# RMS norm sums taken with tokens on partitions, root and reciprocal on 128x4, scale spread by identity products

## Chip, core and metric

One core of a Trainium2 chip runs the whole program in one launch. The metric is device time in microseconds; smaller is better. The numbers below are from three timed runs and one profiled execution of the kernel before.

## The reference

The program takes one sequence of 512 tokens of width 1024 through three layers, all in float32. Layer 1 is an RWKV-7 time mix and a gated convolution FFN, layer 2 is latent attention (MLA) and the same kind of FFN, layer 3 is a pooled branch, a windowed attention and a gated FFN. What matters here is that every layer normalises before and after its parts, thirteen times in all:

```python
def rmsnorm(x, g):
    xf = x.astype(jnp.float32)
    y = xf * lax.rsqrt(jnp.mean(xf * xf, axis=-1, keepdims=True) + NORM_EPS)
    return (y * g.astype(jnp.float32)).astype(x.dtype)

    h = rmsnorm(x, norm_g[layer, 0])                       # layers 1 and 2
    x = x + rmsnorm(m, norm_g[layer, 1])
    f = conv_ffn(rmsnorm(x, norm_g[layer, 2]), ...)
    x = x + rmsnorm(f, norm_g[layer, 3])
```

The latent attention has two more (c_kv and c_q) and one on its input, and the third layer has one before its mixing, one before its FFN and one at the end.

## The kernel before

Activations lie transposed: channels on the 128 partitions, the 512 tokens along the free axis, so a vector of 1024 channels is eight tiles of 128x512. A dense product (`dense`, L1586) goes unit by unit; a unit is one tile of 128 output channels and takes, for each of its input tiles, three matmuls of 128x512 at L1601 (high weights with high activations, low with high, high with low). Four slots of weights and PSUM banks 0 to 3 turn over between units. Weights come by DMA; ACT makes the high part (L513) and DVE the low part (L930) two units ahead. `over_units` (L176) runs the units of a phase in a loop on each engine, with a first round of four taken out of the loop where `peel` is 1.

A norm is a chain over three engines:

- ACT squares a tile (`square`, L519) into one of two buffers `sq`.
- PE adds over channels (`sum_squares`, L1615; the matmul is L1620): a 128x128 matrix of ones stands in the array, the squared tile of 512 columns is moved through it, and bank 7 then holds the sum of every token, the same in all 128 partitions. A float32 matmul shows in the trace as two loads and two passes.
- ACT takes the root of sum / n + eps over the whole bank (L526, 128x512), and DVE its reciprocal (`root`, L936, 128x512) into `rstd`.
- DVE multiplies with `rstd`: in `residual` (L951, then the addition L954), `normed` (L965), for `hp` (L1027), in the gate and activation steps of the FFNs (L1307 to L1324), and at the end (L1580).

The thirteen norms and their tiles are n_mix 8, n_wo 8, n_f0 8, n_f0out 8, n_mla 8, n_ckv 2, n_cq 3, n_ow 8, n_f1 8, n_f1out 8, n_in 8, n_f2 8 and n_final 8; 93 tiles. They differ in where PE takes their sums:

- n_wo, n_f0out, n_ow, n_f1out, n_f2 and n_final are norms of a product's output (`norm_of`): the sum of a tile stands behind the next unit, and that of the last tile behind the last unit (L1606 to L1613).
- n_f0 and n_f1 are taken in unit 0 of the FFN's first product f0gu0 or f1gu0 (`norm_in`): the sum of a tile stands ahead of the three matmuls with that tile (L1596). The FFN multiplies with unscaled inputs there and applies `rstd` to its outputs, so that units can begin before `rstd` is there.
- n_mix, n_mla and n_in are taken by themselves, ahead of the product that needs them (L1625); n_ckv likewise, ahead of qd, whose operand doesn't depend on it.
- n_cq is taken between the four token blocks of `values(0)` (L1900).

The order on each engine is written out by hand, and semaphores (`sq_ready`, `sum_ready`, `std_ready`, `rstd_ready`, ...) tie the engines together. TensorE's clock has two levels, 1.2 and 2.4 GHz; the profile gives it as a share, 0.50 and 1.00.

Of the kernel before, what the change touches and what calls it, by code (L numbers as in the profile page):

```python
# [154 lines left out]
for _name, (_, _n) in NORMED_AT.items():  # L155
    SCALED_AT[_name] = _first
    _first += 0 if _name in LATE_NORM else _n

RESID_AT = {"w_o": 0, "f0": 8, "o_w": 16, "f1": 24}
# [57 lines left out]
def build(nc, dram, out_d):  # L217
    with ExitStack() as ctx:
# [44 lines left out]
        def vec(name, j, rows=slice(0, P)):  # L263
            return column(vecs, VEC[name][0], j, rows)
# [77 lines left out]
        def signals(text):  # L342
            return [ctx.enter_context(nc.semaphore(n)) for n in text.split()]
# [3 lines left out]
            for n in ("w_loaded", "w_high", "w_split", "unit_done", "bank_free"))  # L347
        (const_loaded, x_loaded, x_back, sq_ready, sq_used, sum_ready, std_ready, rstd_ready, omu_ready) = signals(
            "const_loaded x_loaded x_back sq_ready sq_used sum_ready std_ready rstd_ready omu_ready")
        (resid_tmp, x_ready, normed_tmp, normed_high, normed_low, h_ready, out_ready, out_stored) = signals(  # L350
# [39 lines left out]
        def half_blocks(ap, lv, odd):  # L390


            pairs = ap.rearrange("p (b two s) -> p b two s", two=2, s=2 ** lv)
            return pairs[:, :, odd, :]

        def fixed_wait(eng):
# [111 lines left out]
        def _(act):  # L508
# [12 lines left out]
            def root_mean(name):  # L521
                i, first, n = NORM_AT[name]
                act.wait_ge(sum_ready, i + 1)
                if i:
                    act.wait_ge(rstd_ready, i)
                act.activation(std[:, :], bank[7][:, :], ACT.Sqrt, scale=1.0 / (n * P),  # L526
                               bias=const("eps")).then_inc(std_ready, 1)
# [83 lines left out]
            act.wait_ge(h_ready, DT + 1)  # L611
            act.wait_ge(omu_ready, 1)
            mix_tiles("r")
# [311 lines left out]
        def _(dve):  # L925
            def low(name, i, r, c):
# [4 lines left out]
                                  ALU.subtract).then_inc(w_split[r], 1)  # L931

            def root(name):
                i = NORM_AT[name][0]
                dve.wait_ge(std_ready, i + 1)
                dve.reciprocal(rstd[:, :], std[:, :]).then_inc(rstd_ready, 1)  # L936
                dve.wait_ge(rstd_ready, i + 1)

# [8 lines left out]
            def residual(name, gain, tag=None):  # L947

                for j in range(DT):
                    k = RESID_AT[name] + j  # L950
                    dve.scalar_tensor_tensor(tmp[j % 2][:, :], m[:, j, :], vec(gain[0], gain[1] + j), rstd[:, :],  # L951
                                             ALU.mult, ALU.mult).then_inc(resid_tmp, 1)
                    dve.wait_ge(resid_tmp, k + 1)
                    dve.tensor_tensor(x[:, j, :], x[:, j, :], tmp[j % 2][:, :], ALU.add).then_inc(x_ready, 1)  # L954
                    if tag and j:
                        gained_low(tag, j - 1)
                if tag:
                    gained_low(tag, DT - 1)

            def normed(name, src, gain, dst):  # L960

                first, n = NORMED_AT[name]

                def scale(j):
                    dve.scalar_tensor_tensor(tmp[j % 2][:, :], src(j), vec(gain[0], gain[1] + j), rstd[:, :],  # L965
                                             ALU.mult, ALU.mult).then_inc(normed_tmp, 1)
                if first:
                    dve.wait_ge(normed_low, first)
                scale(0)
                for j in range(n):  # L970
                    if j + 1 < n:
                        if j >= 1:
                            dve.wait_ge(normed_low, first + j)
                        scale(j + 1)
                    dve.wait_ge(normed_high, first + j + 1)
                    dve.tensor_tensor(dst[1][:, j, :], tmp[j % 2][:, :], dst[0][:, j, :].bitcast(F32),
                                      ALU.subtract).then_inc(normed_low, 1)
# [45 lines left out]
            mu0 = VEC["mu"][0]  # L1023
            dve.tensor_scalar(omu[:, :], vecs[:, mu0:mu0 + 48], -1.0, 1.0, ALU.mult, ALU.add).then_inc(omu_ready, 1)
            root("n_mix")
            for j in range(DT):
                dve.scalar_tensor_tensor(hp[:, j, 1:T + 1], x[:, j, :], vec("norm_g", j), rstd[:, :],  # L1027
                                         ALU.mult, ALU.mult).then_inc(h_ready, 1)
# [268 lines left out]
            def ffn(tag):  # L1297
                for p, kt in enumerate(PARTS):
                    hidden = HIDDEN_AT[tag] + sum(PARTS[:p])

                    def gate_up(i, r, c):
                        h = 2 * i + (hidden + r // 2)
                        if r % 2 == 0:
                            dve.wait_ge(unit_done[r], c + 1)
                            if tag == "f2":
                                dve.wait_ge(gate_act, h)
                                dve.tensor_tensor(gconv[:, :], bank[r][:, :], rstd[:, :], ALU.mult)\  # L1307
                                    .then_inc(bank_free[r], 1)
                                return
                            ft = 2 * i + (sum(PARTS[:p]) + r // 2)  # L1310
                            base = VEC["conv"][0] + (0 if tag == "f0" else FT * 4)
                            dve.wait_ge(conv_done, h)
                            dve.tensor_tensor(gpad[:, 2:T + 2], bank[r][:, :], rstd[:, :], ALU.mult)\  # L1313
                                .then_inc(bank_free[r], 1)
# [7 lines left out]
                        else:  # L1322
                            dve.wait_ge(gate_act, h + 1)
                            dve.tensor_tensor(gact[0][:, :], gact[0][:, :], rstd[:, :], ALU.mult).then_inc(act_scaled, 1)  # L1324
                            dve.wait_ge(unit_done[r], c + 1)
# [27 lines left out]
            dve.memset(gpad[:, 0:2], 0.0).then_inc(zeroed, 1)  # L1353
            dve.wait_ge(zeroed, 2)
            ffn("f0")
# [112 lines left out]
            dve.memset(gpad[:, 0:2], 0.0).then_inc(zeroed, 1)  # L1468
            dve.wait_ge(zeroed, 3)
            ffn("f1")  # L1470
# [9 lines left out]
            wait_evacuated(dve, "in")  # L1480
            dve.wait_ge(zeroed, 5)
            wins = 0
# [96 lines left out]
            for j in range(DT):  # L1579
                dve.scalar_tensor_tensor(x[:, j, :], x[:, j, :], vec("norm_final", j), rstd[:, :],  # L1580
                                         ALU.mult, ALU.mult).then_inc(out_ready, 1)
# [3 lines left out]
        def _(pe):  # L1585
            def dense(name, operand, ready=None, then=None, norm_of=None, norm_in=None):  # L1586

                def body(i, r, c):  # L1590
# [13 lines left out]
                    if then is not None:  # L1604
                        then(i, r)
                    if norm_of is not None and SLOTS * i + r:  # L1606
                        sum_squares(norm_of, SLOTS * i + r - 1)
                if norm_of is None:
                    over_units(pe, name, body, peel=int(norm_in is not None))
                else:  # L1610
                    for u in range(UNITS[name]):
                        body(u // SLOTS, u % SLOTS, START[name][u % SLOTS] + u // SLOTS)
                    sum_squares(norm_of, UNITS[name] - 1)  # L1613

            def sum_squares(name, j):  # L1615
                i, first, n = NORM_AT[name]
                if i and j == 0:
                    pe.wait_ge(std_ready, i)
                pe.wait_ge(sq_ready, first + j + 1)
                mm = pe.matmul(bank[7][:, :], const("ones"), sq[(first + j) % 2][:, :], start=(j == 0),  # L1620
                               stop=(j == n - 1))
                mm.then_inc(sum_ready if j == n - 1 else sq_used, 1)

            def norm(name):
# [6 lines left out]
            pe.wait_ge(const_loaded, 32)  # L1631
            norm("n_mix")
            for phase in ("r", "k"):
                q, _, src = MIXES[phase]
                dense(phase, lambda r: opnd[src], lambda r, k: pe.wait_ge(mix_low, q * DT + k + 1))
# [227 lines left out]
            def ffn(tag):  # L1863
                for p, kt in enumerate(PARTS):
                    hidden = HIDDEN_AT[tag] + sum(PARTS[:p])
                    dense(f"{tag}gu{p}", lambda r: opnd["a"], normed(tag),
                          norm_in={"f0": "n_f0", "f1": "n_f1"}.get(tag) if p == 0 else None)

# [7 lines left out]
            ffn("f0")  # L1876
            norm("n_mla")
            dense("kvd", lambda r: opnd["a"], normed("kv"))
            norm("n_ckv")
            dense("qd", lambda r: opnd["b"], normed("q"))  # L1880

            def values(n):
# [4 lines left out]
                for e, tok in enumerate(V_ORDER):  # L1887
# [11 lines left out]
                    if n == 0 and e < 3:  # L1899
                        sum_squares("n_cq", e)  # L1900

            values(0)
# [89 lines left out]
            ffn("f1")  # L1992
            norm("n_in")
            dense("in", lambda r: opnd["a"], normed("in"))
            pe.wait_ge(pool_loaded, 16)
# [195 lines left out]
```

## Time and profile before

| | before |
|---|---|
| timed runs | 2460.6, 2457.75, 2460.69 us; median 2460.6 |
| profiled execution | 2461.67 us, of which 2459.9 us are the span from the first to the last instruction |
| mean granted clock of TensorE | 0.949 |
| PE busy | 2260.1 us, 92% of the span |
| DVE busy | 1315.0 us, 53% |
| ACT busy | 947.1 us, 39% |
| sums of squares, L1620 | 186 passes on PE, 104.6 us busy, 662 ns each |
| reciprocals of the norms, L936 | 13 on DVE, 43.6 us busy, 3353 ns each |

PE is the engine that is busy nearly always, so its idle stretches and its work decide the time; ends of matmuls are modelled, and passes overlap in the records. Idle time of DVE and ACT costs nothing unless PE waits for it.

### The profile page before, as it was taken

The page shows a single profiled execution, that of the slowest core. Times are in us where ns is not written, and L with a number is a line of the kernel's source. Part 1 is how long each engine was busy: PE and PEld are TensorE (multiplying, and loading weights), DVE is VectorE, ACT ScalarE, POOL GpSimd, SP SyncE. Part 2 cuts the span into 40 slices and gives each one's busy share as a digit, 9 for nine tenths or more (in the row PEclk, how much of TensorE's full clock was granted, in tenths as well). Part 3 has the DMA queues.
Part 4 walks back from the last instruction along what each step waited for, and adds up shares of the span by engine and source line. Part 5 has one row for each costly group of instructions (what it writes and reads, how often), then busy time and mean ns, then how long its engine had stood idle before and what let it go on. Part 6 is the DMA issues. An engine that isn't in the chain of part 4 may idle for free.

```text
span 2459.9 us, 37782 instructions
## 1 busy us (share of the span) xinstructions
PE 2260.1 (92%) x14874; PEld 1738.1 (71%) x14874; DVE 1315.0 (53%) x2058; ACT 947.1 (39%) x1508; POOL 60.5 (2%) x84
## 2 busy tenths in 40 slices
PE   5989999987899999789998999997877999999997
PEld 3846666675688888467776888884644887888885
DVE  5566777753664645655627646456355334434343
ACT  4563433423542323346645423233244433322222
POOL 0001111110000000000000000000000000000000
PEclk8989999978999999899999999998866999999999
DMA  3300000004132332111211322321100332332321
GB/s 123 102 21 23 17 23 15 6 3 148 58 104 94 101 95 86 35 52 32 64 61 57 106 94 94 94 88 55 68 0 4 98 102 80 108 95 94 103 86 60
DMA packets 53024, 168.80 MB, mean 69 GB/s; under 512 B 6920, under 2 KB 11144, under 8 KB 52768
## 3 DMA queue, kind: packets, MB, share of 16 engines
q1 hardware_dynamic: 52896, 167.00, 21.5%
q8 instruction: 91, 1.49, 0.3%
q14 instruction: 37, 0.30, 0.0%
HBM read 164.88 MB, written 2.10 MB: 68 GB/s over the span
## 4 chain that ended last, share of the span: by engine, by line
PE 82%; DVE 13%; ACT 2%; issue 2%; DMA 0%; SPq 0%; DVEq 0%; ACTq 0%
PE bank L1601 61%; PE bank L1620 2%; PE bank L1670 2%; PE bank L1919 2%; PE bank L2024 1%; PE bank L1753 1%; DVE rstd L936 1%; PE bank L1956 1%; PE bank L1938 1%; PE bank L1734 1%; PE bank L2016 1%; DVE rw_k_inv L1080 1%; PE bank L2038 1%; PE bank L1779 1%; DVE x L954 1%
## 5 line engine op out<-in xcount | busy, mean ns | idle before, releaser
L1601 PE MATMUL bank<-a_hi,w_hi 128*128 128x512 f32 x1488 | 598.3, 402 | 40.1 <-DVE w_lo L930 20.1
L1601 PE MATMUL bank<-a_hi,w_lo 128*128 128x512 f32 x1488 | 583.6, 392 | 0.0
L1601 PE MATMUL bank<-a_lo,w_hi 128*128 128x512 f32 x1488 | 583.3, 392 | 0.0
L930 DVE TENSOR_TENSOR w_lo<-w_raw,w_hi 128x1024 fp32r<-128x1024 f32 (+3 forms) x322 | 361.5, 1124 | 300.4 <-ACT w_hi L513 294.7
L513 ACT ACTIVATE w_hi<-w_raw 128x1024 fp32r<-128x1024 f32 (+3 forms) x322 | 310.6, 970 | 183.6 <-PE bank L1601 179.6
L1601 PEld LDWEIGHTS bank<-a_hi,w_hi 128*128 128x128 f32 x1488 | 281.9, 189 | 119.6 <-issue 38.1
L1601 PEld LDWEIGHTS bank<-a_hi,w_lo 128*128 128x128 f32 x1488 | 282.2, 190 | 63.4 <-issue 6.8
L1601 PEld LDWEIGHTS bank<-a_lo,w_hi 128*128 128x128 f32 x1488 | 282.0, 190 | 59.4
L1601 PE MATMUL bank<-b_hi,w_hi 128*128 128x512 f32 x640 | 260.5, 407 | 20.4 <-DVE b_lo L988 19.9
L1601 PE MATMUL bank<-b_lo,w_hi 128*128 128x512 f32 x640 | 251.1, 392 | 0.0
L1601 PE MATMUL bank<-b_hi,w_lo 128*128 128x512 f32 x640 | 251.1, 392 | 0.0
L1601 PEld LDWEIGHTS bank<-b_hi,w_hi 128*128 128x128 f32 x640 | 121.0, 189 | 56.3 <-issue 24.0
L1620 PE MATMUL bank<-sq,consts 128*128 128x512 f32 x186 | 104.6, 662 | 46.2 <-ACT sq L519 46.0
L1601 PEld LDWEIGHTS bank<-b_hi,w_lo 128*128 128x128 f32 x640 | 121.5, 190 | 28.5 <-issue 4.6
L1601 PEld LDWEIGHTS bank<-b_lo,w_hi 128*128 128x128 f32 x640 | 121.1, 189 | 25.6
L761 ACT ACTIVATE b_hi<-tmp 128x512 f32 (+1 forms) x66 | 41.7, 632 | 172.2 <-DVE tmp L1328 172.2
L752 ACT ACTIVATE gconv<-gpad,vecs 128x512 f32<-128x512 f32 x44 | 35.9, 817 | 184.0 <-DVE gpad L1313 184.0
L1620 PEld LDWEIGHTS bank<-sq,consts 128*128 128x128 f32 x186 | 36.4, 208 | 77.9 <-issue 49.4
L1332 DVE TENSOR_TENSOR b_lo<-tmp,b_hi 128x512 f32 (+1 forms) x66 | 45.7, 692 | 57.1 <-ACT b_hi L761 57.1
L1670 PE MATMUL bank<-v_mix,v_raw 128*128 128x512 f32 (+1 forms) x164 | 75.4, 557 | 0.0
L936 DVE RECIPROCAL rstd<-std 128x512 f32<-128x512 f32 x13 | 43.6, 3353 | 56.2 <-ACT std L526 56.2
L504 POOL TENSOR_TENSOR rw_off<-rw_ab,consts 128x256 f32<-128x256 f32 x80 | 60.3, 768 | 471.4 <-DVE rw_ab L1144 352.4
(296 smaller groups left out, 2892.8 us busy)
## 6 DMA issues: line engine op xcount, KB each, us to landing
w_raw<-in_f0gu SPq DMA_DIRECT2D x44, 512.0 KB, 3.5
w_raw<-in_f1gu SPq DMA_DIRECT2D x44, 512.0 KB, 3.5
w_raw<-in_f2gu SPq DMA_DIRECT2D x44, 512.0 KB, 3.5
w_raw<-in_f0dn SPq DMA_DIRECT2D x16, 512.0 KB, 3.5
w_raw<-in_f1dn SPq DMA_DIRECT2D x16, 512.0 KB, 3.5
w_raw<-in_mix SPq DMA_DIRECT2D x16, 512.0 KB, 3.6
w_raw<-in_f2dn SPq DMA_DIRECT2D x16, 512.0 KB, 3.5
w_raw<-in_in SPq DMA_DIRECT2D x10, 512.0 KB, 3.4
```

What stands on the lines that cost most here:

```text
L504: pool.tensor_tensor(off[p][:, :, :], ab[p][:, :, :], mask, ALU.mult).then_inc(off_ready, 1)
L513: act.activation(w_hi[r][:, 0:n, :], raw[r][:, 0:n, :], ACT.Copy).then_inc(w_high[r], 1)
L752: act.activation(gconv[:, :], gpad[:, 2:T + 2], ACT.Identity, scale=column(vecs, base + 2, 4 * ft), bias=column(vecs, base + 3, 4 * ft))\
L761: act.activation(tile(opnd["b"][0], 2 * i + r // 2), tmp[(r // 2) % 2][:, :], ACT.Copy)\
L930: dve.tensor_tensor(w_lo[r][:, 0:n, :], raw[r][:, 0:n, :], w_hi[r][:, 0:n, :].bitcast(F32), ALU.subtract).then_inc(w_split[r], 1)
L936: dve.reciprocal(rstd[:, :], std[:, :]).then_inc(rstd_ready, 1)
L954: dve.tensor_tensor(x[:, j, :], x[:, j, :], tmp[j % 2][:, :], ALU.add).then_inc(x_ready, 1)
L1332: dve.tensor_tensor(tile(opnd["b"][1], t), tmp[par][:, :], tile(opnd["b"][0], t).bitcast(F32), ALU.subtract).then_inc(bank_free[r], 1)
L1601: mm = pe.matmul(bank[r][:, :], w[r][:, k, :], a[:, k, :], start=(k == 0 and n == 0), stop=(k == kt - 1 and n == 2))
L1620: mm = pe.matmul(bank[7][:, :], const("ones"), sq[(first + j) % 2][:, :], start=(j == 0), stop=(j == n - 1))
L1670: mm = pe.matmul(bank[V_BANK][:, lo:hi], v_raw[q % 2][:, k, :], v_mix[:, k, lo:hi], start=(k == 0 and lo == 0), stop=(k == DT - 1), skip_g ...
L1919: mm = pe.matmul(bank[u % 2][:, :], w[r][:, k, :], a[:, k, :], start=(k == 0 and n == 0), stop=(k == HEAD_TILES[u % 3] - 1 and n == 2))
```

## The change

A squared tile is now the stationary side of the sum: four matmuls, one for each block of 128 tokens, each with the 128x128 block of squares in the array and one column of ones moved through it. They put the sums of the block's tokens into one column of bank 7, with tokens on partitions, so that bank 7 holds 128x4 at the end. Root and reciprocal work on 128x4. Then PE brings the result back to all partitions (`spread`): four matmuls, each with one column of the reciprocals, broadcast to 128 columns, as the stationary side, and the identity moved through it; they write 128x512 into bank 5 or 6, in turn from norm to norm. DVE's multiplications read that bank in place of `rstd`; for n_f0, n_f1 and n_f2 a copy to `rstd` in SBUF comes first.

PE issues the spread right behind the sums for n_mix, n_mla, n_in and the norms of outputs (n_f2 apart); behind unit 0 of f0gu0, f1gu0 and f2gu0 for n_f0, n_f1 and n_f2, for which f2gu0's first round is taken out of the loop as well; behind unit 0 of qd for n_ckv; and behind the fourth token block of `values(0)` for n_cq. The signal `omu_ready` is merged into `zeroed`, whose counts move by one, and the one that became free is `rstd_spread`.

```diff
+SPREAD_AT, _first = {}, 0
+for _name in NORM_AT:
+    SPREAD_AT[_name] = _first + 1
+    _first += 1 + int(_name in ("n_f0", "n_f1", "n_f2"))
...
+        std_tok, rstd_tok = std[:, 0:TT], std[:, 8:8 + TT]
+
+        def spread_bank(name):
+            return 5 + NORM_AT[name][0] % 2
...
-                act.activation(std[:, :], bank[7][:, :], ACT.Sqrt, scale=1.0 / (n * P),
+                act.activation(std_tok, bank[7][:, 0:TT], ACT.Sqrt, scale=1.0 / (n * P),
                                bias=const("eps")).then_inc(std_ready, 1)
...
             def root(name):
                 i = NORM_AT[name][0]
                 dve.wait_ge(std_ready, i + 1)
-                dve.reciprocal(rstd[:, :], std[:, :]).then_inc(rstd_ready, 1)
-                dve.wait_ge(rstd_ready, i + 1)
+                dve.reciprocal(rstd_tok, std_tok).then_inc(rstd_ready, 1)
+                dve.wait_ge(rstd_spread, SPREAD_AT[name])
+                scale_by[0] = bank[spread_bank(name)]
+                if name in ("n_f0", "n_f1", "n_f2"):
+                    dve.tensor_copy(rstd[:, :], scale_by[0][:, :]).then_inc(rstd_spread, 1)
+                    dve.wait_ge(rstd_spread, SPREAD_AT[name] + 1)
+                    scale_by[0] = rstd
...
-                    dve.scalar_tensor_tensor(tmp[j % 2][:, :], m[:, j, :], vec(gain[0], gain[1] + j), rstd[:, :],
+                    dve.scalar_tensor_tensor(tmp[j % 2][:, :], m[:, j, :], vec(gain[0], gain[1] + j), scale_by[0][:, :],
                                              ALU.mult, ALU.mult).then_inc(resid_tmp, 1)
...
                     mm.then_inc(unit_done[r], 1)
                     if then is not None:
                         then(i, r)
+                    if spread_in is not None and isinstance(i, int) and i == 0 and r == 0:
+                        spread(spread_in)
...
                     sum_squares(norm_of, UNITS[name] - 1)
+                    if norm_of != "n_f2":
+                        spread(norm_of)
...
-                mm = pe.matmul(bank[7][:, :], const("ones"), sq[(first + j) % 2][:, :], start=(j == 0),
-                               stop=(j == n - 1))
+                for b in range(TT):
+                    mm = pe.matmul(bank[7][:, b:b + 1], sq[(first + j) % 2][:, b * P:(b + 1) * P], const("ones", hi=1),
+                                   start=(j == 0 and b == 0), stop=(j == n - 1), skip_group_check=True)
                 mm.then_inc(sum_ready if j == n - 1 else sq_used, 1)
+
+            def spread(name):
+
+                pe.wait_ge(rstd_ready, NORM_AT[name][0] + 1)
+                for b in range(TT):
+                    mm = pe.matmul(bank[spread_bank(name)][:, b * P:(b + 1) * P],
+                                   rstd_tok[:, b:b + 1].broadcast_to([P, P]), const("ident"), start=True, stop=True)
+                mm.then_inc(rstd_spread, 1)
...
             norm("n_mix")
+            spread("n_mix")
...
-            dense("qd", lambda r: opnd["b"], normed("q"))
+            dense("qd", lambda r: opnd["b"], normed("q"), spread_in="n_ckv")
...
                     if n == 0 and e < 3:
                         sum_squares("n_cq", e)
+                    elif n == 0:
+                        spread("n_cq")
```

## Rows read from the trace of the kernel before

**Rows 1.** The page, part 4: the chain that ended last, by engine.

```profile
PE 82%; DVE 13%; ACT 2%; issue 2%; DMA 0%; SPq 0%; DVEq 0%; ACTq 0%
```

**Rows 2.** Groups by line and shape, DVE and ACT: busy us, mean ns.

```profile
L936 DVE RECIPROCAL rstd<-std 128x512 f32<-128x512 f32 x13 | 43.6, 3353 | 56.2 <-ACT std L526 56.2
...
L951 DVE SCALAR_TENSOR_TENSOR tmp<-m,vecs,rstd 128x512 f32<-128x512 f32 x32 | 23.9, 746 | 0.1
...
L1521 DVE SCALAR_TENSOR_TENSOR s<-late,consts,bank 128x384 f32<-128x384 f32 x16 | 9.8, 611 | 5.7 <-PE bank L2016 5.7
...
L1538 DVE RECIPROCAL stat<-stat 128x1 f32<-128x1 f32 x32 | 5.2, 164 | 1.1
...
L894 ACT ACTIVATE stat<-vecs,stat 128x1 f32 x32 | 8.9, 278 | 0.0
```

**Rows 3.** The chain from the end of w_o into f0gu0: start us, us, what.

```profile
590.26 0.86 PE bank L1620 x2
...
616.50 5.50 PE bank L1601 x24
...
623.34 1.14 PE bank L1620 x2
...
625.22 3.36 DVE rstd L936
...
631.50 2.05 PE bank L1620 x2
633.55 1.28 PE bank L1601 x3
```

**Rows 4.** The whole chain, longest pieces: start us, us, what.

```profile
646.32 329.85 PE bank L1601 x1455
```

**Rows 5.** Timelines of seven stretches: start us, us, engine, line, operation, count.

```profile
14.47 0.50 PEld L1620 LDWEIGHTS bank<-sq,consts 128*128 128x128 f32 x2 [14.47 <-issue]
...
15.49 0.34 PEld L1620 LDWEIGHTS bank<-sq,consts 128*128 128x128 f32 x1 [0.52 <-issue]
...
24.45 0.69 ACT L526 ACTIVATE std<-bank,consts 128x512 f32<-128x512 f32 x1
...
623.34 0.30 PEld L1620 LDWEIGHTS bank<-sq,consts 128*128 128x128 f32 x2 [1.32 <-ACT sq L519]
...
1015.26 0.50 PEld L1620 LDWEIGHTS bank<-sq,consts 128*128 128x128 f32 x2 [7.42 <-issue]
...
1016.59 0.29 PEld L1620 LDWEIGHTS bank<-sq,consts 128*128 128x128 f32 x1 [0.82 <-ACT sq L519]
...
1024.24 0.63 ACT L519 ACTIVATE sq<-x 128x512 f32<-128x512 f32 x1 [0.76 <-DVE x L954]
...
1026.08 0.69 ACT L526 ACTIVATE std<-bank,consts 128x512 f32<-128x512 f32 x1 [1.22 <-PE bank L1620]
...
1088.53 3.35 DVE L936 RECIPROCAL rstd<-std 128x512 f32<-128x512 f32 x1 [10.23 <-ACT std L526]
...
1088.77 0.40 PE L1895 MATMUL bank<-w_hi,ckv_lo 128*128 128x512 f32 x1
...
1243.52 1.86 PEld L1956 LDWEIGHTS bank<-v_all,prob_t 128*128 128x128 f32 x16
```

**Rows 6.** Stretches: length, busy us (count) of PE, PEld, DVE, ACT, POOL; granted clock, DMA.

```profile
524.40:534.60 10.20, 9.76 (x170) 9.29 (x171) 5.40 (x15) 1.74 (x5) 2.85 (x5) 0.50 0.01 3
541.50:548.20 6.70, 5.41 (x217) 4.75 (x211) 3.47 (x11) 0.00 (x0) 0.00 (x0) 1.00 0.01 2
...
626.80:631.40 4.60, 0.00 (x0) 0.00 (x0) 4.50 (x6) 1.24 (x2) 0.00 (x0) 0.50 0.00 0
631.40:637.00 5.60, 5.50 (x9) 3.07 (x10) 5.50 (x10) 3.63 (x6) 0.00 (x0) 0.50 0.00 0
637.00:646.30 9.30, 9.30 (x30) 5.41 (x30) 8.09 (x12) 5.30 (x9) 0.00 (x0) 1.00 0.01 2
```

**Rows 7.** Groups by line and shape, PE, 524.4 to 538.

```profile
L1753 PE MATMUL bank<-rw_inv_t,rw_prod 64*64 64x32 f32 x112 | 6.7, 289 | 0.0
```

More of the change, by code:

```diff
@@ L347, in build @@
             for n in ("w_loaded", "w_high", "w_split", "unit_done", "bank_free"))
-        (const_loaded, x_loaded, x_back, sq_ready, sq_used, sum_ready, std_ready, rstd_ready, omu_ready) = signals(
-            "const_loaded x_loaded x_back sq_ready sq_used sum_ready std_ready rstd_ready omu_ready")
+        (const_loaded, x_loaded, x_back, sq_ready, sq_used, sum_ready, std_ready, rstd_ready, rstd_spread) = signals(
+            "const_loaded x_loaded x_back sq_ready sq_used sum_ready std_ready rstd_ready rstd_spread")
         (resid_tmp, x_ready, normed_tmp, normed_high, normed_low, h_ready, out_ready, out_stored) = signals(
@@ L611, in _ @@
             act.wait_ge(h_ready, DT + 1)
-            act.wait_ge(omu_ready, 1)
+            act.wait_ge(zeroed, 2)
             mix_tiles("r")
@@ L931, in low @@
                                   ALU.subtract).then_inc(w_split[r], 1)
+            scale_by = [None]
             def root(name):
@@ L964, in scale @@
                 def scale(j):
-                    dve.scalar_tensor_tensor(tmp[j % 2][:, :], src(j), vec(gain[0], gain[1] + j), rstd[:, :],
+                    dve.scalar_tensor_tensor(tmp[j % 2][:, :], src(j), vec(gain[0], gain[1] + j), scale_by[0][:, :],
                                              ALU.mult, ALU.mult).then_inc(normed_tmp, 1)
@@ L1023, in _ @@
             mu0 = VEC["mu"][0]
-            dve.tensor_scalar(omu[:, :], vecs[:, mu0:mu0 + 48], -1.0, 1.0, ALU.mult, ALU.add).then_inc(omu_ready, 1)
+            dve.tensor_scalar(omu[:, :], vecs[:, mu0:mu0 + 48], -1.0, 1.0, ALU.mult, ALU.add).then_inc(zeroed, 1)
             root("n_mix")
             for j in range(DT):
-                dve.scalar_tensor_tensor(hp[:, j, 1:T + 1], x[:, j, :], vec("norm_g", j), rstd[:, :],
+                dve.scalar_tensor_tensor(hp[:, j, 1:T + 1], x[:, j, :], vec("norm_g", j), scale_by[0][:, :],
                                          ALU.mult, ALU.mult).then_inc(h_ready, 1)
@@ L1306, in gate_up @@
                                 dve.wait_ge(gate_act, h)
-                                dve.tensor_tensor(gconv[:, :], bank[r][:, :], rstd[:, :], ALU.mult)\
+                                dve.tensor_tensor(gconv[:, :], bank[r][:, :], scale_by[0][:, :], ALU.mult)\
                                     .then_inc(bank_free[r], 1)
@@ L1312, in gate_up @@
                             dve.wait_ge(conv_done, h)
-                            dve.tensor_tensor(gpad[:, 2:T + 2], bank[r][:, :], rstd[:, :], ALU.mult)\
+                            dve.tensor_tensor(gpad[:, 2:T + 2], bank[r][:, :], scale_by[0][:, :], ALU.mult)\
                                 .then_inc(bank_free[r], 1)
@@ L1323, in gate_up @@
                             dve.wait_ge(gate_act, h + 1)
-                            dve.tensor_tensor(gact[0][:, :], gact[0][:, :], rstd[:, :], ALU.mult).then_inc(act_scaled, 1)
+                            dve.tensor_tensor(gact[0][:, :], gact[0][:, :], scale_by[0][:, :], ALU.mult).then_inc(act_scaled, 1)
                             dve.wait_ge(unit_done[r], c + 1)
@@ L1353, in _ @@
             dve.memset(gpad[:, 0:2], 0.0).then_inc(zeroed, 1)
-            dve.wait_ge(zeroed, 2)
+            dve.wait_ge(zeroed, 3)
             ffn("f0")
@@ L1468, in _ @@
             dve.memset(gpad[:, 0:2], 0.0).then_inc(zeroed, 1)
-            dve.wait_ge(zeroed, 3)
+            dve.wait_ge(zeroed, 4)
             ffn("f1")
@@ L1480, in _ @@
             wait_evacuated(dve, "in")
-            dve.wait_ge(zeroed, 5)
+            dve.wait_ge(zeroed, 6)
             wins = 0
@@ L1579, in _ @@
             for j in range(DT):
-                dve.scalar_tensor_tensor(x[:, j, :], x[:, j, :], vec("norm_final", j), rstd[:, :],
+                dve.scalar_tensor_tensor(x[:, j, :], x[:, j, :], vec("norm_final", j), scale_by[0][:, :],
                                          ALU.mult, ALU.mult).then_inc(out_ready, 1)
@@ L1585, in _, with dense @@
         def _(pe):
-            def dense(name, operand, ready=None, then=None, norm_of=None, norm_in=None):
+            def dense(name, operand, ready=None, then=None, norm_of=None, norm_in=None, spread_in=None):
                 def body(i, r, c):
@@ L1608, in dense @@
                 if norm_of is None:
-                    over_units(pe, name, body, peel=int(norm_in is not None))
+                    over_units(pe, name, body, peel=int(spread_in is not None and UNITS[name] > SLOTS))
                 else:
@@ L1866, in ffn @@
                     dense(f"{tag}gu{p}", lambda r: opnd["a"], normed(tag),
-                          norm_in={"f0": "n_f0", "f1": "n_f1"}.get(tag) if p == 0 else None)
+                          norm_in={"f0": "n_f0", "f1": "n_f1"}.get(tag) if p == 0 else None,
+                          spread_in="n_" + tag if p == 0 else None)
                     def hidden_low(r, k):
@@ L1877, in _ @@
             norm("n_mla")
+            spread("n_mla")
             dense("kvd", lambda r: opnd["a"], normed("kv"))
             norm("n_ckv")
-            dense("qd", lambda r: opnd["b"], normed("q"))
+            dense("qd", lambda r: opnd["b"], normed("q"), spread_in="n_ckv")
             def values(n):
@@ L1993, in _ @@
             norm("n_in")
+            spread("n_in")
             dense("in", lambda r: opnd["a"], normed("in"))
```

## The prediction

> **What bounds the kernel now.** I read the chain that ended last first: 82% of the span is PE, and only 13% is DVE [rows 1]. So a change in a norm counts where the chain leaves PE for it, and anything that lengthens PE's own work counts nearly everywhere else. Next came the groups by line. The reciprocal of 128x512 takes 3.353 us, thirteen times [rows 2], and each has a square root of 128x512 ahead of it, 0.69 us (24.45) [rows 5]. Then the chain piece by piece around one norm, n_wo [rows 3]: the last sum from 623.34 to 624.48, the root, the reciprocal at 625.22 for 3.36, and only then DVE's residual. PE stands idle throughout. Nine of the thirteen reciprocals lie on the chain like this (n_mix, n_wo, n_f0out, n_mla, n_cq, n_ow, n_f1out, n_in, n_final). The other four (n_f0, n_ckv, n_f1, n_f2) do not: at n_f0 the chain has PE at L1601 without a gap from 646.32 on for 1455 passes [rows 4], and DVE's reciprocal runs beside it; n_ckv, n_f1 and n_f2 look alike.
>
> **What goes.** In a critical norm the root shrinks from 128x512 to 128x4. The nearest row is an activation on 128x1 at 0.278 us [rows 2]; with 0.27 for four columns 0.42 goes. The reciprocal's two rows, 0.164 for one column and 3.353 for 512 [rows 2], give 0.0062 a column, so four cost 0.18 and 3.17 goes. Together -3.59.
>
> **What comes in its place: the spread.** Four fp32 products of 128 columns are eight passes. A 512-column fp32 pass is 0.43 (0.86 for two, 590.26) [rows 3], so 128 columns cost 0.11 each at 2.4 GHz, 0.9 for eight. With 0.1 from DVE to PE and 0.2 from the last pass to DVE that is about 1.24 on the path. Net of a critical norm at 2.4 GHz: -3.59 + 1.24 = **-2.35**. At 1.2 GHz every pass doubles (three passes of L1601 take 1.28 at 633.55, twice the 0.69 that 24 in 5.50 give [rows 3]); the spread is then 0.9 longer. DVE reading its scale from PSUM instead of SBUF: a 128x384 operation from PSUM takes 0.611, a 128x512 one from SBUF 0.746 [rows 2]; both are about 1.5 ns a column, so I take no difference.
>
> **What the sums cost now.** This is the term on which the sign hangs. Before, a tile's sum was two loads and two 512-column passes. Now it is eight loads of 128x128 and eight one-column passes, so weight loading sets the time. Sixteen loads in a row with 64-column passes between took 1.86 (1243.52); with 0.19 for the last, 0.11 for each further one; two from an idle array took 0.30 (623.34), which gives the same 0.11. So eight take 0.89, as much as the old sum's 0.86: at 2.4 GHz nothing changes for the 48 tiles that stand between units of L1601 (590.26). At 1.2 GHz two loads took 0.50 (1015.26) where one alone took 0.29 (1016.59) [rows 5]: 0.21 for each further load, 1.68 for a tile. The bounds of that price: 0.16, if the second load counts in full with the 0.34 of a load behind another (15.49), and 0.25, half of the pair.
>
> Which clock? In the stretch 524.40 to 534.60 PE and its loads were busy for 9.76 and 9.29 of 10.2 us, mostly with small matmuls of 64x64 tiles and 32 moving columns [rows 7], and the granted clock stayed at 0.50, that is 1.2 GHz; in 631.40 to 637.00, with wide passes, it stood at 0.50 only until 637, and then was 1.00 [rows 6]. I read it so that loads with hardly any streaming don't bring the clock up. One-column passes stream less than any of these rows. The Trainium skill ("TensorE: Matmul & The Clock Gate", section "What's actually happening") says that the clock follows how busy PE has recently been; taken plainly, a PE that is gapless with loads would count as busy, and rival A below is what it would give. The first of the two stretches speaks against that reading.
>
> So in my likeliest case the sums that begin on an idle PE run at 1.2 GHz to their end:
> - **n_mla, n_in.** Squares arrive every 1.39 us (0.63 and 0.76 idle, 1024.24), sums take 1.68: from 1015.26 they end at 1028.7, the root starts at 1029.0 instead of 1026.08 [rows 5], 2.9 later; -3.59, and a spread at 1.2 GHz of 2.15: +1.45 each, **+2.9**.
> - **n_mix.** 64 loads of 0.21 from 14.47 end at 27.9; root at 28.1 instead of 24.45 [rows 5]: 3.7 - 3.59 + 2.25 = **+2.35**.
> - **n_f0, n_f1.** Their sums lie inside unit 0 of the FFN's first product. It lasted from 631.50 to 647.01 (the last three passes at 646.32 and 0.69), 15.5 us, because the clock rose on the way [rows 6]. Where it doesn't rise, each of eight tiles takes 1.68 for its sum and 1.28 for its passes: 8 x 2.96 = 23.7, +8.2. The spread stands on PE's path before unit 1: 1.7. Unit 1 then begins at 1.2 GHz, where every tile of it loses 0.59 (1.28 against 0.69); between none and three tiles I take 1.0. Together 10.9 each, **+21.8**. The copy to SBUF that follows hides behind unit 1, as the reciprocal did [rows 4].
> - **n_ckv, n_f2.** Spread on a gapless PE, 0.9 each: **+1.8**. The shorter reciprocal gives nothing here: it was hidden.
> - **n_wo, n_f0out, n_ow, n_f1out, n_final.** 5 x -2.35 = -11.75. The last wide pass before n_wo's spread ends at 622.00, the spread starts about 2.9 us later; from 626.80 on the clock stood at 0.50 with the old sums [rows 6], and one-column sums may hold it up for less long, so I take two of the five spreads at 1.2 GHz (+1.8) and 0.2 for their loads: **-9.75**.
> - **n_cq.** PE's last pass ahead of the spread ends at 1089.0 (1088.77 and 0.23 [rows 5]), so DVE can scale at about 1090.1, where the old reciprocal ended at 1091.9 (1088.53 and 3.35): **-1.85**.
>
> Sum: 2.9 + 2.35 + 21.8 + 1.8 - 9.75 - 1.85 = +17.25. The profiled execution took 2461.67 (span 2459.9 and 1.8 around it), so 2478.9; it lies 1.1 above the median of the runs, 2460.6, so 2478 against that. With loads at 0.16 the sum by the same steps is +3 (n_f0 and n_f1 7.7 each; n_mla, n_in and n_mix -1 each), with 0.25 it is +30 (13.4 each; 4 and 4.9): 2463 to 2491 is this case's own range.
>
> The same page of the Trainium skill (section "LDWEIGHTS (loading the stationary operand)") gives a load by its columns alone, 107 ns for 128, whatever the clock; by it unit 0 would be 8 x (0.86 + 1.28), the sum -6 and the time 2455. The rows agree with it at 2.4 GHz (0.11) and differ at 1.2 (0.21), and I go by them.
>
> What is moved and waited for: PE now waits for DVE's reciprocal at each spread. Behind it stand only matmuls that need the scaled tiles anyway, except at n_f0, n_f1, n_f2 and n_ckv, where unit 1 stands behind; there root and reciprocal are ready some 0.85 after the last sum (0.2, 0.27, 0.18 and the hand-offs), within the unit's last three passes at 1.2 GHz (1.28) and 0.17 after them at 2.4 (0.69). No DMA is added or moved, and SP and POOL get nothing.
>
> **Rivals** to the forecast, which is slower above all by unit 0 at 1.2 GHz.
> A, faster and on the other side: the clock rises as before, because loads count as work. Then eight critical norms give -2.35, n_cq -1.85, n_ckv and n_f2 +1.8, and n_f0 and n_f1 1.06 each (spread, and that 0.17): -16.7, **2444**. For it: in 541.50 to 548.20 many small matmuls (217 in 6.7 us, PE busy 5.41) ran at 1.00 [rows 6]. Against: the stretch at 524.40. It decides from the point at which the sums of n_f0 run at 0.11 a load.
> B, about the same: the clock stays low in the pure sums, but it comes up midway in unit 0 (+4 instead of +8.2, no loss in unit 1), or loads at 1.2 GHz are spaced by 0.16: +3 to +7, **2463 to 2468**.
> That the change doesn't do what it says is hardly possible: it replaces every use of the wide reciprocal.
>
> **How the numbers follow.** A measurement can tell this kernel's time to about 0.2%, 4.9 us, so "same" is 2455.7 to 2465.5. Chances: the forecast 0.62, A 0.20, B 0.18. All of A is faster; B is split between same and slower: faster 0.20, same 0.10, slower 0.70 (0.62 and half of B). The range runs from 2448, which takes in B and the upper end of A, to the forecast's upper bound 2491; about 0.16 of A and 0.04 above are left out.
>
> **What would show it.** Right: granted clock 0.50 in the sums of n_mix, n_f0, n_mla, n_f1 and n_in; loads of one-column sums at 0.34 with 0.21 between; unit 0 of f0 and f1 near 24 us; reciprocals of 0.18; the first residual after n_wo 2.35 earlier from the last sum. Wrong: clock 1.00 by the middle of unit 0 (then A or B), loads spaced evenly at 0.11, or a one-column pass that takes longer than its load, which would slow the 48 tiles between units as well and pass 2491.

## The result, and the profile after

The changed kernel takes 2487.57 us (median of four runs, 2482.98 to 2491.16) against 2460.43 for the kernel before (2457.75 to 2460.69): 1.0112 times as long, 95% interval 1.0093 to 1.013, or 27 us more. The forecast was 2478 with a range of 2448 to 2491, and slower with a chance of 0.7. The profiled execution is the longest of the four, 2491.16 us (span 2489.4), 29.5 above the profiled execution of before.

From the page of the changed kernel, the busy time of the engines, and the chain that ended last by engine and by line:

```profile
PE 2318.7 (93%) x15536; PEld 1850.5 (74%) x15536; DVE 1276.7 (51%) x2061; ACT 941.7 (38%) x1508; POOL 60.5 (2%) x84
...
PE 85%; DVE 10%; ACT 2%; issue 2%; DMA 0%; SPq 0%; DVEq 0%; ACTq 0%
PE bank L1618 61%; PE bank L1642 4%; PE bank L1701 2%; PE bank L1954 2%; PE bank L2060 1%; PE bank L1784 1%; PE bank L1991 1%; PE bank L1973 1%; PE bank L1765 1%; PE bank L2052 1%; DVE rw_k_inv L1097 1%; PE bank L2074 1%; PE bank L1650 1%; PE bank L1810 1%; DVE tmp L999 1%
```

PE has 59 us more of busy time and takes 85% of the chain instead of 82% [rows 1]; the sums (L1642) alone have 4% of it. DVE's share fell from 13 to 10%. So the wait for DVE went away as meant, and more than that came back on PE. The groups by line and shape of the changed kernel (busy us, mean ns):

```profile
L1642 PE MATMUL bank<-consts,sq 128*128 128x1 f32 x744 | 119.7, 286 | 28.9 <-ACT sq L529 28.9
```

```profile
L948 DVE RECIPROCAL std<-std 128x4 f32<-128x4 f32 x13 | 2.3, 177 | 73.4 <-ACT std L536 73.3
```

```profile
L536 ACT ACTIVATE std<-bank,consts 128x4 f32<-128x4 f32 x13 | 3.4, 264 | 28.9 <-PE bank L1642 28.8
```

Reciprocals of 0.177 us (0.18 forecast) instead of 3.353 [rows 2], roots of 0.264 (0.27) instead of 0.69 [rows 5]: the small operations cost what their nearest rows said. The sums' 744 one-column passes show 286 ns each, but they overlap. What they cost stands in the chain of the changed kernel from the end of w_o through unit 0 of f0gu0 (start us, us, what), next to [rows 3]:

```profile
625.82 1.07 PE bank L1642 x8
...
627.44 1.17 PE bank L1650 x8
...
628.64 0.76 DVE tmp L968
...
631.53 1.84 PE bank L1642 x8
633.37 1.49 PE bank L1618 x3
634.86 1.50 PE bank L1642 x8
636.36 1.49 PE bank L1618 x3
...
654.28 1.49 PE bank L1618 x3
655.77 1.71 PE bank L1650 x8
```

From the last sum to the first residual it is 2.82 us (625.82 to 628.64). It was 5.27 in the kernel before, from 623.34 [rows 3] to this line of its chain:

```profile
628.61 0.76 DVE tmp L951
```

That is -2.45 for n_wo, where -2.35 was forecast for a spread at 2.4 GHz. Then unit 0 begins, and each of its eight tiles takes 1.49 for three passes and 1.50 for a sum (the first sum 1.84), to the last: 24.2 us from 631.53 to 655.77, where it was 15.5 [rows 3, 4]. The spread stands behind it with 1.71. The granted clock, in stretches of the same execution (length, busy us and count of PE, PEld, DVE, ACT, POOL, clock, DMA share, GB/s):

```profile
14.60:28.50 13.90, 13.79 (x64) 13.73 (x64) 0.00 (x0) 5.51 (x9) 0.00 (x0) 1.00 0.10 38
631.40:655.70 24.30, 24.17 (x89) 21.88 (x90) 13.76 (x22) 10.30 (x16) 0.00 (x0) 0.50 0.00 1
1025.00:1039.00 14.00, 13.61 (x64) 13.64 (x64) 9.03 (x14) 4.65 (x8) 0.00 (x0) 0.50 0.00 1
1233.20:1241.10 7.90, 5.78 (x34) 3.99 (x33) 6.77 (x14) 5.75 (x14) 0.00 (x0) 1.00 0.21 68
1242.90:1256.50 13.60, 12.27 (x47) 9.85 (x46) 3.83 (x12) 4.24 (x16) 0.00 (x0) 0.50 0.00 1
```

PE is busy for 24.17 of 24.30 us in unit 0, and the clock stays at 0.50, 1.2 GHz, to the end of it; in [rows 6] it had risen at 637.00. The same holds for n_mla's sums (1025 to 1039), for n_f1 (unit 0 from 1322.00 to 1346.23, 24.2 us) and for n_in. For n_mix the first row has 1.00, but its 64 loads take 13.73 us, as long as n_mla's 64 at 0.50 (13.64); the profile has no change of the clock on record before 150 us, so there the loads tell the level and the row does not. The timeline of n_mla's sums gives the price of a load:

```profile
1025.36 4.77 PEld L1642 LDWEIGHTS bank<-consts,sq 128*128 128x128 f32 x22 [2.59 <-issue]
```

Twenty-two loads in 4.77; with 0.33 for the last, 0.21 for each. That is the 0.21 that the forecast took out of two rows [rows 5].

Where the 29.5 us lie, read from the start of each norm's first square and of its successor's in both profiles (the 0.04 that each of 42 sums between units costs is taken out of its norm's stretch and stands in a row of its own; the measured rows add up to 29.4 by rounding):

| stretch | forecast | measured |
|---|---|---|
| n_mix | +2.35 | +2.2 |
| n_f0, n_f1 with unit 0, spread and start of unit 1 | +21.8 | +11.3, +10.9 |
| n_mla, n_in | +2.9 | +1.5, +1.5 |
| n_wo, n_f0out, n_ow, n_f1out, n_final | -9.75 | -2.45, -1.5, -1.9, -1.5, -2.4 |
| 42 sums between units | 0 | +1.5 |
| kvd and qd with n_ckv | +0.9 | -0.5 |
| n_cq to the end of the heads | -1.85 | +6.9 |
| third layer's mixing stage | 0 | +1.3 |
| n_f2 and its FFN | +0.9 | +2.55 |
| sum | +17.25 | +29.5 |

### The profile page after: what moved, and what is told of

It reads as the page before. It is cut to its first block, busy times and chain, and to the rows that moved or that the text cites. A ratio compares the mean times of both kernels' runs of the same rounds, so it can differ in the third digit from the quotient of the medians.

```text
span 2489.4 us, 39103 instructions
## 1 busy us (share of the span) xinstructions
PE 2318.7 (93%) x15536; PEld 1850.5 (74%) x15536; DVE 1276.7 (51%) x2061; ACT 941.7 (38%) x1508; POOL 60.5 (2%) x84
## 4 chain that ended last, share of the span: by engine, by line
PE 85%; DVE 10%; ACT 2%; issue 2%; DMA 0%; SPq 0%; DVEq 0%; ACTq 0%
PE bank L1618 61%; PE bank L1642 4%; PE bank L1701 2%; PE bank L1954 2%; PE bank L2060 1%; PE bank L1784 1%; PE bank L1991 1%; PE bank L1973 1%; PE bank L1765 1%; PE bank L2052 1%; DVE rw_k_inv L1097 1%; PE bank L2074 1%; PE bank L1650 1%; PE bank L1810 1%; DVE tmp L999 1%
## 5 line engine op out<-in xcount | busy, mean ns | idle before, releaser
L1618 PE MATMUL bank<-b_hi,w_hi 128*128 128x512 f32 x640 | 254.5, 398 | 16.6 <-DVE b_lo L1005 16.1
L1618 PEld LDWEIGHTS bank<-b_hi,w_hi 128*128 128x128 f32 x640 | 120.9, 189 | 47.1 <-issue 14.6
L1642 PEld LDWEIGHTS bank<-consts,sq 128*128 128x128 f32 x744 | 126.7, 252 | 37.2 <-issue 26.4
L1642 PE MATMUL bank<-consts,sq 128*128 128x1 f32 x744 | 119.7, 286 | 28.9 <-ACT sq L529 28.9
L529 ACT ACTIVATE sq<-x 128x512 f32<-128x512 f32 x56 | 35.1, 628 | 101.5 <-DVE x L1588 31.5
```

Of the source, the lines that this page charges most:

```text
L529: act.activation(sq[(first + j) % 2][:, :], source(j), ACT.Square).then_inc(sq_ready, 1)
L1618: mm = pe.matmul(bank[r][:, :], w[r][:, k, :], a[:, k, :], start=(k == 0 and n == 0), stop=(k == kt - 1 and n == 2))
L1642: mm = pe.matmul(bank[7][:, b:b + 1], sq[(first + j) % 2][:, b * P:(b + 1) * P], const("ones", hi=1), start=(j == 0 and b == 0), stop=(j = ...
```

## The experiments

Each kernel is the changed one with an edit. All times are medians beside runs of the kernel before on the same chip, whose medians lay at 2460.0 to 2460.7.

**128 columns instead of one (e1_wide).**

```diff
-                act.activation(std_tok, bank[7][:, 0:TT], ACT.Sqrt, ...)
+                act.activation(std_tok, bank[7][:, :].rearrange("p (b m) -> p b m", m=P)[:, :, 0], ACT.Sqrt, ...)
...
-                    mm = pe.matmul(bank[7][:, b:b + 1], sq[...][:, b * P:(b + 1) * P], const("ones", hi=1), ...)
+                    mm = pe.matmul(bank[7][:, b * P:(b + 1) * P], sq[...][:, b * P:(b + 1) * P], const("ones"), ...)
```

> Kernel after, with one edit: each block of squares is multiplied with all 128 columns of ones instead of one (the root reads every 128th column). Loads and passes are as many as before this edit; only the columns streamed in a pass grow from 1 to 128. Theory (the weight loads of the one-column sums don't hold TensorE's clock up, and everything around them runs at 1.2 GHz): the clock rises inside the sums as it did in the kernel before, unit 0 of f0gu0 and f1gu0 falls from 24.2 us to 15.5 to 16.5, the sums of n_mla and n_in end 2.5 to 3 us sooner after their first square, and the time is 2444 to 2450. Rival 1 (eight loads a tile cost what they cost, whatever is streamed): unit 0 stays near 24 us, 2485 to 2491. Rival 2 (a pass over 128 columns is paid on top of its load): every tile's sum between units grows from 0.79 to about 1.7 us, and the time is above 2500.

Measured: 2447.74 us (2446.2 to 2449.22), 0.9949 of before, interval 0.9932 to 0.9966. The same sums with 128 times the columns take 40 us out of the changed kernel. From the chain of this kernel at the end of f0gu0's unit 0, and from its stretches in n_f0 and n_mla:

```profile
642.77 0.89 PE bank L1642 x8
643.66 0.69 PE bank L1618 x3
644.35 1.03 PE bank L1650 x8
```

```profile
629.10:632.50 3.40, 3.40 (x15) 3.11 (x15) 3.33 (x6) 2.23 (x4) 0.00 (x0) 0.50 0.00 0
632.50:645.30 12.80, 12.43 (x84) 10.90 (x83) 10.05 (x16) 7.79 (x13) 0.00 (x0) 1.00 0.01 1
1011.40:1014.80 3.40, 3.40 (x16) 3.40 (x17) 3.33 (x6) 1.26 (x2) 0.00 (x0) 0.50 0.00 0
1014.80:1022.00 7.20, 6.53 (x50) 5.79 (x49) 5.34 (x8) 3.15 (x5) 0.00 (x0) 1.00 0.01 2
```

The clock is at 0.50 only where the sums begin, and at 1.00 from 632.50 and 1014.80 on. A tile's sum then takes 0.89 with 128 columns a pass, so the columns hide behind the loads, and rival 2 is out as well as rival 1: eight loads a tile lengthen nothing once the clock is up. Unit 0 lasts 15.5 us (628.85 to 644.35), and its chain now runs through DVE's residuals, 2.05 a tile (0.67, 0.69 and 0.66 for the three operations, and the steps between them), not through PE.

**n_f0 and n_f1 put back (e2_f0f1_old).**

The edit in part; the spread of these two norms is left out as well.

```diff
+                if name in ("n_f0", "n_f1"):
+                    mm = pe.matmul(bank[7][:, :], const("ones"), sq[(first + j) % 2][:, :], start=(j == 0), stop=(j == n - 1))
+                    mm.then_inc(sum_ready if j == n - 1 else sq_used, 1)
+                    return
...
+                    act.activation(std[:, :], bank[7][:, :], ACT.Sqrt, scale=1.0 / (n * P), bias=const("eps"))
...
+                    dve.reciprocal(rstd[:, :], std[:, :]).then_inc(rstd_ready, 1)
```

> Kernel after, with n_f0 and n_f1 alone put back: ones as the stationary side, root and reciprocal on 128x512, no spread. Theory (two thirds and more of the loss lie in unit 0 of the two FFNs): unit 0 lasts 15.5 us again, no spread stands before unit 1, about 11 us each are won: 2464 to 2468. Rival (the loss is spread over all the sums and spreads): less than half of that, 2475 or more.

Measured: 2462.59 us (ten runs, 2455.76 to 2471.08), 1.0006 of before (0.9993 to 1.0018): 25 us less than the changed kernel and 1.4 below the expectation. Nearly all of the loss is these two norms, and the other eleven together come out even. The profiled execution is the longest of the ten: its first layer, from n_mix to n_wo, takes 9.2 us more than that of the changed kernel (see "What stays open").

**128 columns for the sums that stand alone (e5_pure_wide) and for n_f0 and n_f1 (e6_f0f1_wide).**

```diff
+                w = P if name in ("n_mix", "n_mla", "n_in") else 1
                 for b in range(TT):
-                    mm = pe.matmul(bank[7][:, b:b + 1], ..., const("ones", hi=1), ...)
+                    mm = pe.matmul(bank[7][:, b * P:b * P + w], ..., const("ones", hi=w), ...)
```

The second has ("n_f0", "n_f1") in the first line. In both the root reads every 128th column, as in e1.

> Kernel after, with 128 columns of ones moved instead of one for n_mix, n_mla and n_in alone, the three norms whose sums stand by themselves. Theory: the clock rises within their sums, the root of n_mla and n_in starts 2.5 to 3 us sooner after the first square (14.3 us in after) and their spread takes 1.2 instead of 2.1; n_mix 2 to 3; about 10 us in all: 2475 to 2480. Rival (these sums are bound by the arrival of the squares, and the clock costs nothing there): 2484 to 2490.

Measured: 2476.24 us (2475.14 to 2479.31), 1.0064 (1.0046 to 1.0082): 11.3 less than the changed kernel, within the expectation (2475 to 2480). Between the first squares of n_mla and n_ckv this profile has 2.4 us less than the kernel before, where the changed one has 1.5 more.

> Kernel after, with 128 columns of ones moved instead of one for n_f0 and n_f1 alone. Theory: unit 0 of f0gu0 and f1gu0 lasts 15 to 16.5 us again, as with the old sums of e2, and what is left against e2 is the two spreads ahead of unit 1, 1.0 us each: 2463 to 2468, that is 0 to 4 above e2. Rival (the eight loads of a tile lengthen unit 0 at 2.4 GHz too): 2472 or more.

Measured: 2468.84 us (ten runs, 2462.61 to 2474.2), 1.0031 (1.0018 to 1.0045): 18.7 less than the changed kernel, but 6 above e2 and 1 above the expectation. In its profile n_f0 and n_f1 cost 1.05 and 1.03 against the kernel before, which is the spread. The other 4 of the 6 above e2 are not in these stretches; its profiled execution has one of the falls of the clock in the heads that are told of below, and whether that is what the median shows is open.

**Work added to unit 0 (e8_filler2, e9_filler4).** The sums keep one column.

```diff
+                        if norm_in is not None and isinstance(i, int) and i == 0 and r == 0:
+                            for _ in range(2):
+                                pe.matmul(bank[4][:, :], w_hi[r][:, k, :], hi[:, k, :], start=True, stop=True)
                         for n, (w, a) in enumerate(((w_hi, hi), (w_lo, hi), (w_hi, lo))):
```

The second has range(4).

> Kernel after with work added: in unit 0 of f0gu0 and f1gu0, behind each tile's one-column sum, two more matmuls of 128x512 into bank 4, which nothing reads. The sums keep their one column. Theory (the level of the clock hangs on how much PE streams, wherever it comes from): either the added passes bring the clock up, unit 0 then takes about 16.5 us (DVE's pace, 2.05 a tile) though it does more, and the time falls to 2465 to 2472; or they are too few, unit 0 stays at 1.2 GHz and grows by 8 x 2 x 0.43 = 6.8 us each, 2499 to 2505. Rival (it is the moving side of the sums itself, their form, that costs): the time rises by the added passes at 2.4 GHz, 3.6 us each, and the clock plays no part: 2493 to 2496.

Measured: 2505.53 us (2499.19 to 2508.21), 0.5 above the second branch of the expectation. The clock did not rise (0.50 from 628.3 to 665.9), and unit 0 takes 31.06 us (632.50 to 663.56), 6.8 more, as that branch has it. A tile takes 3.84 instead of 2.99: the two added passes show 1.06, and the three behind them 1.28 instead of 1.49.

```profile
655.88 1.50 PE bank L1645 x8
657.38 1.06 PE bank L1619 x2
658.44 1.28 PE bank L1621 x3
```

> The same with four added matmuls a tile. Theory: with the clock up unit 0 takes 8 x (0.89 + 7 x 0.23) = 20 us at most, against 24.2 without the added work, and the time is 2473 to 2483; if the clock stays at 1.2 GHz even so, 8 x (1.68 + 7 x 0.43) = 37 us and 2510 to 2516. Rival: above 2498 with the clock as in after.

Measured: 2493.44 us in one run, between the two numbers of the theory and below the rival's. The first layer, ahead of the work added, takes 9.2 us more in this execution than in the changed kernel's (see "What stays open"), so the total tells little and the chain has to be read: the clock rose inside unit 0, but only at 654.4, behind three tiles.

```profile
649.80 1.50 PE bank L1645 x8
651.30 1.92 PE bank L1619 x4
653.21 1.28 PE bank L1621 x3
654.49 0.82 PE bank L1645 x8
655.32 1.04 PE bank L1619 x4
656.36 0.69 PE bank L1621 x3
...
667.08 0.89 PE bank L1653 x8
```

The same one-column sum takes 1.50 before that point and 0.79 after it, three passes 1.28 and 0.69. Unit 0 lasts 27.0 us (640.07 to 667.08) with seven wide passes a tile; the changed kernel, with three, needs 24.2. So the sums' form costs nothing by itself; the clock does. PE was occupied all the time at both levels (14.33 of 14.33 us from 640.07 to 654.40 at 0.50, 12.50 of 12.50 from 654.50 to 667.00 at 1.00), so occupation alone does not tell the level. The size of the expectation was wrong: it took the clock to be up from the first tile on.

**n_cq put back (e4_cq_old).** The edit of e2 with "n_cq".

> Kernel after, with n_cq alone put back. In the profile of after the first matmul of the heads came 10.84 us later than before, 11.15 later at n_cq's first square: the norm gained 0.3 and not the 1.85 forecast. Theory (behind n_cq ACT's copies of the value tiles out of PSUM set the pace, so that the earlier scale is of no use): from n_cq's first square to the first matmul of the heads 17.3 to 17.9 us, as in both kernels (17.6 before, 17.3 after). Rival (the norm is on the path and its spread is what costs): 18.5 or more, or under 17.

Measured: 2491.52 us in one run; from n_cq's first square (1092.93) to the first matmul of the heads 17.61 us, as in the kernel before (17.63), and 17.31 in the changed one. The chains of this kernel and of the changed one:

```profile
1100.02 3.36 DVE rstd L955
...
1108.55 1.96 ACT v_all L801 x4
...
1110.54 3.46 PE bank L1972 x8
```

```profile
1101.58 5.72 PE bank L1928 x24
...
1107.81 2.05 ACT v_all L795 x4
...
1109.90 8.84 PE bank L1954 x30
```

With the old norm, the chain runs through the reciprocal and DVE's scaling; with the new one it runs through PE's 24 passes for the second group of value tiles (L1928). Both end in ACT's four copies of value tiles out of PSUM (2 us), behind which the heads begin. The 24 passes were there before as well, beside the norm: they ended 14.6 us after n_cq's first square in the kernel before, and end at 14.7 in the changed one. DVE begins to scale 1.7 us sooner (9.9 us after that square instead of 11.6), but the copies, which need those passes, begin only 0.3 sooner. That is all that the earlier scale gives.

**Four norms put back, nine with 128 columns (e3_mixed).** The edits of e1 and e2 together, the latter with ("n_f0", "n_f1", "n_ckv", "n_f2").

> The sums of e1_wide, and the four norms whose reciprocal was hidden (n_f0, n_f1, n_ckv, n_f2) put back as they were before; nine norms have the small root and the spread. Theory: nothing is left that lengthens PE's work, and each norm on the path gains 1.45 (spread at 1.2 GHz) to 2.35 us (at 2.4), n_cq 0.3: 2442 to 2448, faster than the kernel before by 12 to 18. Rival (the small root and the spread give nothing, because the wait moves to ACT or to the sums): 2458 to 2462.

Measured: 2442.4 us (2437.44 to 2444.9), 0.9923 of before (0.9906 to 0.9939): faster than both kernels, by 18 and 45 us, and within the expectation (2442 to 2448). In its profile n_f0, n_f1 and n_f2 take as long as in the kernel before, to 0.04 us, where e1 has 1.02, 1.05 and 1.08 more. From n_wo's last sum to its first residual it has 2.92 us:

```profile
620.12 1.17 PE bank L1658 x8
...
621.84 1.17 PE bank L1668 x8
...
623.04 0.76 DVE tmp L979
```

**The changed kernel once more (e7_after_again).**

> Kernel after, unchanged, for a second profile. In the first the clock fell to 1.2 GHz from 1242.9 to 1256.5, in the last heads of the latent attention, where the kernel before had 2.4, and the time from the first matmul of the heads to n_ow's first square grew by 7.2 us. If that is chance, some profile of this kernel shows no such fall, and is 5 to 6 us shorter there; if the change brings it about, this one shows it again. Both give the same time otherwise, 2483 to 2492.

Measured: 2494.48 us in one run, 2.5 above the expectation; the clock fell in the heads again, from 1242.8 to 1259.9. So both profiles of the changed kernel have it. It is seen in the profiles of e3, e4, e6 and e8 too, but not in those of e1, e2, e5 and e9, nor in the one of before, and the runs do not follow one line: e2 and e5 have the one-column sums of most norms and no fall in the heads, e3 has none of them and a fall.

## Why the prediction was right

- **The clock in the sums.** The forecast rested on one stretch of the kernel before, in which PE was occupied and the clock low [rows 6, 7], against rival A. The Trainium skill ("TensorE: Matmul & The Clock Gate", section "What's actually happening") lets the clock follow how busy PE has been. Read plainly, the trace does not agree: 24.17 us of 24.30 occupied, with loads and one-column passes between the wide ones, left it at 0.50, and e1, with the same loads and 128 columns moved, has 1.00 from 632.50 on. Rival A's reason, that loads count as work, is thereby out; its sum for a clock that rises as before, 2444, is near e1's 2447.74. Nor is it one-column passes alone that go with the low level: in the third layer's mixing of the kernel before, passes of 128 to 384 columns occupy PE for 14.00 of 14.00 us at 0.50 (1797.00 to 1811.00). How much PE has to do for the clock to rise does not come out of these runs.
- **Unit 0.** Forecast 23.7 us, +8.2, spread 1.7, start of unit 1 about 1.0: 10.9 each. Measured 24.2, +8.7, 1.71, and 11.3 and 10.9 in all. e2, without these two norms, is 25 us faster.
- **The price of a load.** 0.21 at 1.2 GHz, to the hundredth. The same page of the Trainium skill, section "LDWEIGHTS (loading the stationary operand)", gives a load by its columns alone, an estimated 107 ns for 128 by its formula, without a term for the clock; e1's sums of 0.89 agree at 2.4 GHz (0.11 a load), and 0.21 at 1.2 does not.
- **n_mix, n_mla, n_in and the five norms of outputs.** 5.25 forecast and 5.2 measured for the first three, -9.75 and -9.7 for the five, with spreads of 2.09 at 1.2 GHz behind f0 and f1 (which made them -1.5 instead of -2.4) and of 1.17 at n_wo. e5 shows the first three's loss to be the clock: with 128 columns n_mla takes 2.4 us less than in the kernel before instead of 1.5 more. The spread's 1.24 (its parts, as given, add up to 1.20) took 1.25 at n_wo (627.39 to 628.64), but no row has the 0.1 to PE and the 0.2 to DVE: the chain has 0.04 and 0.03, and 1.17 for the passes instead of 0.9.
- **Where it was off.** The time lies 9.6 us above the forecast and inside the range, but not for the reason that the range's upper end gives, loads of 0.25: they cost 0.21. Of the 12 us between forecast and profile, nearly half is the fall of the clock in the heads (next point), and these terms were mis-sized or left out. "n_cq: -1.85" was -0.3, since the forecast looked at what released DVE and not at PE's value passes and ACT's copies (e4); and PE then began the heads at 1.2 GHz, 1.4 more (10.84 us later than before at the first matmul of the heads, 12.26 soon after). "At 2.4 GHz nothing changes for the 48 tiles": a sum with the 24 passes after it takes 6.39 instead of 6.35, +0.04 for each of the 42 that stand between units, about the 0.03 by which the forecast's own 0.89 exceeds 0.86. n_f2 was to cost its spread alone, but the clock fell from 2109.9 to 2113.3, behind its last one-column sum: 1.7 more, and e1, without that fall, has +1.08 from n_f2 to n_final where the changed kernel has +2.8. The third layer's 1.3 is the clock too: in its mixing the clock stood at 0.50 for 44.4 us (1795.84 to 1840.21), where the kernel before had 41.0 (1770.23 to 1811.19). The other way, n_ckv's 0.9 was paid, but kvd's last unit took 7.09 instead of 8.55 because the clock came up sooner there; that is luck of one execution, since e7, the same kernel, has +1.0 for the stretch where this one has -0.5.
- **What stays open.** The largest single part, 5.8 us, is the clock's fall in the last heads from 1242.9 to 1256.5, 140 us behind n_cq, the last norm ahead of it. The stretch before the fall (1233.20 to 1241.10 above) looks the same in the kernel before:

```profile
1220.95:1228.90 7.95, 5.78 (x34) 4.00 (x34) 6.82 (x14) 5.75 (x14) 0.00 (x0) 1.00 0.17 66
1230.00:1243.00 13.00, 11.57 (x82) 9.41 (x81) 6.12 (x17) 8.48 (x26) 0.00 (x0) 1.00 0.01 2
```

PE is busy for 5.78 us of it in both, and in the kernel before the clock stays at 1.00 behind it. Nor is such a fall bound to the heads: the profiles of e2 and e9 have one as long in the first layer, with only n_mix ahead of it, and there the stretch from n_mix to n_wo is 9.2 us longer than in the changed kernel. From e2:

```profile
277.05:290.70 13.65, 13.65 (x73) 8.66 (x73) 1.42 (x5) 2.45 (x5) 0.00 (x0) 0.50 0.00 1
```

The kernel before may have them as well: five of its 33 timed runs beside the experiments took 2466.2 to 2469.1 us, at a mean clock of 0.948 against 0.949 to 0.953 in the others, but none of the five was profiled. Whether the change brings the fall in the heads about by shifting the work or only meets it is not settled by these runs.

## What to carry to other kernels

When a matmul's moving side becomes narrow, price its weight loads at both levels of the clock, here 0.11 and 0.21 us, and read the level from the profile; a PE that it shows as fully occupied may still stand at half speed, as in 24.17 of 24.30 us here. Where loads set the pace, try a moving side whose passes are as long as a load: here 128 columns took no longer than one at 2.4 GHz (6.37 and 6.39 us for a sum and the 24 passes behind it) and turned 27 us of loss into 12 of gain. And put a spread or any other new step only where the old one was on the chain: the four norms whose reciprocal was hidden were better left as they were.

## What was not expected

In the chain, the 24 wide passes behind a one-column sum take 5.60 us, where they took 5.49 to 5.50 behind the old one [rows 3] and take 5.48 behind a sum with 128 columns. From the chains of the changed kernel and of e1, in w_o, each with the starts of the passes from its timeline:

```profile
605.31 0.79 PE bank L1642 x8
606.10 5.60 PE bank L1618 x24
...
605.15 0.95 PE L1642 MATMUL bank<-consts,sq 128*128 128x1 f32 x8
605.96 0.48 PE L1618 MATMUL bank<-a_hi,w_hi 128*128 128x512 f32 x1
```

```profile
602.59 0.89 PE bank L1642 x8
603.48 5.48 PE bank L1618 x24
...
602.42 1.05 PE L1642 MATMUL bank<-consts,sq 128*128 128x128 f32 x8
603.23 0.47 PE L1618 MATMUL bank<-a_hi,w_hi 128*128 128x512 f32 x1
```

It looks as if the wide passes were slower, but the starts say otherwise: from a sum's first pass to the first wide one it is 0.81 us in both. What differs is only where the chain draws the line, at the modelled end of a sum's last pass, which is shorter with one column; the sum and the 24 passes together take 6.39 and 6.37. So too in unit 0, where the chain has 1.50 and 1.49 for a tile and the forecast had 1.68 and 1.28: 2.99 and 2.96 together. And more work did not bring the clock up in proportion: two wide passes a tile left it at 0.50 for the whole of unit 0, four raised it only behind three tiles, 14.4 us after its start.
